# First stage of a hybrid attention layer: wider modulation pieces, early row squares, modulation by row block, weight sums on VectorE

**Profiler page.** The page is one execution under the profiler, slowest core; times in us unless marked ns, Lnnn a source line. Parts: engine busy times, 40 slices in busy tenths (PEclk is TensorE's granted clock), DMA queues, the critical chain, the costliest instruction groups (busy, mean ns, idle before and its releaser), DMA issues.

```text
span 1962.0 us, 35847 instructions
## 1 busy us (share of the span) xinstructions
PE 1753.9 (89%) x13807; PEld 1521.9 (78%) x13807; DVE 1097.7 (56%) x2155; ACT 662.4 (34%) x1359; POOL 238.6 (12%) x410
## 2 busy tenths in 40 slices
PE   5999989999689999999999999789966676779997
PEld 3888878888688878889999999577744443469997
DVE  5656576555442567444777746468748676143321
ACT  3555565445533222233222211044433332131110
POOL 4000020000001001342000000100030152620000
PEclk9999999999899999999999999869987887669999
DMA  9888786883323312465432332920036686662341
GB/s 249 227 225 224 213 212 181 222 234 115 88 77 105 104 60 83 126 189 171 127 92 76 105 90 66 338 94 1 2 101 212 197 270 198 196 203 74 125 132 46
DMA packets 299541, 286.99 MB, mean 146 GB/s; under 512 B 33701, under 2 KB 285078, under 8 KB 297693
## 3 DMA queue, kind: packets, MB, share of 16 engines
q1 hardware_dynamic: 280249, 226.52, 40.7%
q0 software_dynamic: 18752, 57.58, 8.9%
q10 hardware_dynamic: 370, 0.60, 0.1%
HBM read 268.28 MB, written 29.14 MB: 152 GB/s over the span
## 4 chain that ended last, share of the span: by engine, by line
PE 75%; DVE 6%; SPq 5%; DMA 5%; issue 4%; ACT 3%; POOL 0%; ACTq 0%; POOLq 0%; DVEq 0%
PE bank L1555 6%; PE bank L1557 6%; PE bank L1556 6%; PE bank L1348 4%; PE bank L1349 4%; PE bank L1350 4%; PE bank L1886 3%; PE bank L1888 3%; PE bank L1887 3%; PE bank L1596 3%; PE bank L1299 3%; PE bank L1328 3%; PE bank L1597 3%; PE bank L1598 3%; SPq L1067 2%
## 5 line engine op out<-in xcount | busy, mean ns | idle before, releaser
L1555 PE MATMUL bank<-h_lo,hw_hi 128*128 128x272 f32 x1024 | 304.8, 298 | 0.9 <-DVE hw_lo L2482 0.9
L1557 PE MATMUL bank<-h_hi,hw_hi 128*128 128x272 f32 x1024 | 296.2, 289 | 0.0
L1556 PE MATMUL bank<-h_hi,hw_lo 128*128 128x272 f32 x1024 | 294.8, 288 | 0.0
L1348 PE MATMUL bank<-w1hi,xl 128*128 128x256 f32 x768 | 231.5, 301 | 11.5 <-DVE hraw L2376 9.4
L1349 PE MATMUL bank<-w1lo,xh 128*128 128x256 f32 x768 | 219.4, 286 | 0.0
L1350 PE MATMUL bank<-w1hi,xh 128*128 128x256 f32 x768 | 218.9, 285 | 0.0
L1555 PEld LDWEIGHTS bank<-h_lo,hw_hi 128*128 128x128 f32 x1024 | 192.8, 188 | 9.6 <-issue 9.0
L1556 PEld LDWEIGHTS bank<-h_hi,hw_lo 128*128 128x128 f32 x1024 | 193.2, 189 | 1.5 <-issue 1.0
L1557 PEld LDWEIGHTS bank<-h_hi,hw_hi 128*128 128x128 f32 x1024 | 192.7, 188 | 0.0
L2324 DVE TENSOR_TENSOR xd<-bank,xd 128x256 f32<-128x256 f32 (+1 forms) x256 | 90.1, 414 | 144.7 <-ACT xd L1958 144.3
L1348 PEld LDWEIGHTS bank<-w1hi,xl 128*128 128x128 f32 x768 | 148.6, 193 | 24.7 <-issue 15.3
(11 more groups left out here) (420 smaller groups left out, 3693.6 us busy)
## 6 DMA issues: line engine op xcount, KB each, us to landing
wa<-in_w_ada_dram SPq DMA_DIRECT2D x96, 512.0 KB, 5.3
xnat<-in_cache_a_kv_dram SPq DMA_DIRECT2D x256, 128.0 KB, 4.6
hw_raw<-in_w_in_dram SPq DMA_DIRECT2D x64, 512.0 KB, 3.9
pw_raw<-in_w_in_dram SPq DMA_DIRECT2D x16, 1024.0 KB, 5.9
vr<-in_cache_a_kv_dram POOLq DMA_DIRECT2D x128, 128.0 KB, 4.0
kn<-in_cache_a_kv_dram SPq DMA_DIRECT2D x128, 128.0 KB, 2.2
wo<-in_w_out_dram SPq DMA_DIRECT2D x8, 2048.0 KB, 10.9
w1S<-in_a_cmp_w_dram SPq DMA_DIRECT2D x8, 1024.0 KB, 11.8
```

Source lines behind the costliest of these rows:

```text
L1348: mm(o, lo, wh, start=at, stop=False, skip_group_check=True)
L1555: mm(o, wh, hl[:, k, tc], start=(k == 0), stop=False)
L1556: mm(o, wl, hh[:, k, tc], start=False, stop=False)
L1557: last = mm(o, wh, hh[:, k, tc], start=False, stop=(k == KD - 1))
```

**Timings so far.**

| what | value |
|---|---|
| time, median of 3 runs | 1972.17 us (1967.79 to 1975.18) |
| profiled execution, its own time | 1963.67 us |
| its span | 1962.0 us |
| TensorE busy | 1753.9 us, 89% |
| VectorE, ScalarE, GpSimd busy | 1097.7, 662.4, 238.6 us |
| mean granted TensorE clock | 0.936 |

**Computes.**

```
mod = silu(c) @ w_ada + b_ada                      # 9 rows of c, w_ada is 2048 x 6144 (50 MB)
shift, scale, gate = split(mod, 3)
h = rms_norm(x, norm_g) * (1 + scale) + shift      # x: 512 + 32 rows of 2048
columns of (h @ w_in) -> heads A, B, C and their gates

# head A, per sample sequence (8), for k and v (2): 2048 cached rows, in 16 pages of 128
ch = rows.reshape(128 chunks, 16, 2 heads, 128)    # chunk c and chunk c + 1 form window c
hid = b1 + part0(ch + pe0)[c] + part1(ch + pe1)[c + 1]     # against w1 (4096 x 256)
kc, vc = gelu(hid) @ w2 + b2                       # 127 compressed rows per head
```

**Change tried.**

- Modulation pieces have 512 columns: 12 pieces of two items, each of eight matmuls over eight of the 16 row tiles. Two buffers `wa` of 1 MB hold one item; `load_ada` asks for the next item's pair when an item is done. The 24 items stand at the end of 24 positions (3 to 27, every second or third; 35 to 57, every second). `mpart` is one buffer of 512 columns, `ada_sum` has four matmuls.
- `sum_taps` moves from GpSimd to VectorE, ahead of `rest_of_taps`.
- The squares of x are taken early, in ten half rows (1024 columns) at positions 39, 41, ... 57, from a buffer `xq` of their own that GpSimd's queue fills during groups 8 to 12; the roots come in one step at position 58. x is loaded a second time for the turns; `load_x(0)` and `load_x(1)` stand ahead of group 13's result.
- ScalarE evacuates all 20 turns of x as plain copies of 128x512 (the last four 128x128), and `modulate` applies scale and shift afterwards on VectorE, 16 instructions of 128x512 and eight for the sample rows, ahead of group 15's `hraw`. The first projection job waits for each of the 16.
- Opening: seven small loads go to SP's queue, the first two quarters of w1 to ScalarE's; three of the five bias matmuls and their copies move behind the first row turns; some memsets move to position 5.

```diff
-        wa = [sb(f"wa{i}", P, AQ, at=(big0 + 8 * QW, wa_at)[i // 2] + i % 2 * 4 * AQ) for i in range(4)]
-        mpart = [sb(f"mpart{i}", P, CW, at=big0 + 8 * QW + 8 * AQ + 4 * CW * i) for i in range(2)]
+        AW = 512
+        AQ = KD // 4 * AW
+        wa = [sb(f"wa{i}", P, AQ, at=(big0 + 8 * QW, wa_at)[i]) for i in range(2)]
+        mpart = sb("mpart", P, AW, at=big0 + 8 * QW + 4 * AQ)
+        xq = sb("xq", P, D // 2, at=mask_at)
...
-        SQ_AT = {X0 - 1: 0, X0: 1, X0 + 2: 2, X0 + 3: 3}
+        SCALE_AT = {X0 - 1: 0, X0: 1, X0 + 2: 2}
+        SQ_AT = {39 + 2 * x: x for x in range(2 * (QT + 1))}
+        RSTD_AT = 58
-        ada_slots = [p for p in range(4, NPOS) if not PE1_AT[0] <= p <= PE1_AT[3] + 1][0:2 * NADA]
+        ada_slots = [3 + 9 * n // 4 for n in range(12)] + [35 + 2 * n for n in range(12)]
...
 (SP)
+            for o, i in small_loads[0][6:]:
+                sp.dma_start(o, i).then_inc(s_con, 16)
+            def load_ada(n, kh):
+                if (n, kh) == (0, 0):
+                    sp.wait_ge(b_ps, 5)
+                    sp.wait_ge(b_dma, 16)
+                else:
+                    sp.wait_ge(item_ps, step_of[("ada", n - (kh == 0), 1 - kh)] + 1)
+                for i in range(2):
+                    k0 = 8 * kh + 4 * i
+                    sp.dma_start(v3(wa[i], "p (k n) -> p k n", n=AW), wada[:, k0:k0 + 4, n * AW:(n + 1) * AW]).then_inc(wa_in[i], 16)
-            load_w1(0, 0)
...
-            for i in range(1, 4):
+            for i in range(2, 4):
                 load_w1(0, i)
...
 (GpSimd)
-            def sum_taps(kv, i):
-                pool.wait_ge(w1q_in[i], 16 * (kv + 1 + (i == 1)))
-                nc.gpsimd.tensor_tensor(w1S[i][:, 2048:3072], w1S[i][:, 0:1024], w1S[i][:, 1024:2048], ALU.add).then_inc(w1s_p, 1)
+            def load_half(x):
+                t, h = x // 2, x % 2
+                if x == 0:
+                    pool.wait_ge(item_ps, step_of[("total", 1, 0)] + 1)
+                else:
+                    pool.wait_ge(x_std, x)
+                src = xp[t] if t < QT else I["x_sample"].rearrange("b t d -> (b t) d")
+                pool.dma_start(xq[0:width(t), :], src[:, h * (D // 2):(h + 1) * (D // 2)]).then_inc(s_x[0], 16)
...
+                if g == 13:
+                    load_x(0)
+                    load_x(1)
                 pool.wait_ge(kc_ok, g + 1)
...
+                if DB <= g < DB + QT + 1:
+                    load_half(2 * (g - DB))
+                    load_half(2 * (g - DB) + 1)
                 if g == 13:
-                    for t in range(QT + 1):
+                    for t in range(2, QT + 1):
                         load_x(t)
...
 (TensorE)
-                    for k in range(4):
-                        last = mm(bank[6][32 * k:32 * k + 32, 0:CW], cpad[:, 32 * (4 * i + k):32 * (4 * i + k) + 32], ada_w[:, k, :],
-                                  start=(i == 0), stop=(i == 3), tile_position=(0, 32 * k))
+                    for k in range(8):
+                        if k % 4 == 0:
+                            pe.wait_ge(wa_in[k // 4], 16 * (2 * n + i + 1))
+                        r = 32 * (k % 4)
+                        last = mm(bank[6][r:r + 32, 0:AW], cpad[:, 32 * (8 * i + k):32 * (8 * i + k) + 32], v3(wa[k // 4], "p (k n) -> p k n", n=AW)[:, k % 4, :],
+                                  start=(i == 0 and k < 4), stop=(i == 1 and k >= 4), tile_position=(0, r))
...
-            bias_rows()
+            bias_rows(0)
+            bias_rows(1)
             step(0)
             row_turn(0)
             row_turn(1)
+            for n in range(2, 5):
+                bias_rows(n)
...
                     for k in range(KD):
+                        if j == 0:
+                            pe.wait_ge(h_ready, k + 1)
...
 (ScalarE)
-                mine.link(A(sqd[0:w, 0:D], xrow[t % 2][0:w, :], ACT.Square, accum_out=st[0:w, t:t + 1]))
+                act.wait_ge(s_x[0], 16 * (x + 1))
+                A(xq[0:w, :], xq[0:w, :], ACT.Square, accum_out=st[0:w, x:x + 1]).then_inc(x_std, 1)
...
-                for j in range(4):
-                    k = n % 4 * 4 + j
-                    last = A(o[:, j, :], i[:, j, :], ACT.Identity, scale=asc3[:, k, 0:1], bias=mod3[:, k, 0:1])
-                last.then_inc(x_ev, 1)
+                act.copy(o, i).then_inc(x_ev, 1)
...
 (VectorE)
+            def sum_taps(kv, i):
+                v.wait_ge(w1q_in[i], 16 * (kv + 1 + (i == 1)))
+                V.tensor_tensor(w1S[i][:, 2048:3072], w1S[i][:, 0:1024], w1S[i][:, 1024:2048], ALU.add).then_inc(w1s_p, 1)
...
+            def modulate():
+                v.wait_ge(x_ev, 4 * QT)
+                for k in range(KD):
+                    V.tensor_scalar(hT3[:, k, 0:T], hT3[:, k, 0:T], asc3[:, k, 0:1], mod3[:, k, 0:1], ALU.mult, ALU.add).then_inc(h_ready, 1)
+                v.wait_ge(x_ev, 4 * (QT + 1))
+                for q in range(4):
+                    o = hT3[:, 4 * q:4 * q + 4, T:TT].rearrange("p k (b t) -> p k b t", t=DT)
+                    link(V.tensor_tensor(o, o, asc3[:, 4 * q:4 * q + 4, 1:9].unsqueeze(3).broadcast_to([P, 4, DB, DT]), ALU.mult))
+                    V.tensor_tensor(o, o, mod3[:, 4 * q:4 * q + 4, 1:9].unsqueeze(3).broadcast_to([P, 4, DB, DT]), ALU.add).then_inc(h_ready, 1)
...
                     for m in steps_at.get((p, at), ()):
                         if steps[m][0] == "pe":
+                            sum_taps(steps[m][1], steps[m][2])
                             rest_of_taps(steps[m][1], steps[m][2])
...
+                    if p == NPOS - 1 and at < 2:
+                        scale_x(QT - 1 + at)
+                if p == NPOS - 1:
+                    modulate()
```

More of the change, by code:

```diff
@@ L779, in build @@
             if p == PE1_AT[3] + 1:
-                steps_at[(p, 2)] = [len(steps)]
+                steps_at.setdefault((p, 2), []).append(len(steps))
                 steps.append(("total", 1, 0))
         step_of = {x: n for n, x in enumerate(steps)}
-        taken = [n for n, x in enumerate(steps) if x[0] != "ada" or x[2] == 3]
+        taken = [n for n, x in enumerate(steps) if x[0] != "ada" or x[2] == 1]
         taken_before = [sum(m < n for m in taken) for n in range(len(steps))]
         ADA_END = ada_slots[-1]
-        assert len(step_of) == 10 + 4 * NADA and ADA_END < X0 - 3
-        def by_scalar(n):
-            return n < 4 * QT and n % 2 == 0
-        def x_taken(eng, n):
-            eng.wait_ge(x_ev if by_scalar(n) else h_ready, sum(by_scalar(m) == by_scalar(n) for m in range(n + 1)))
+        assert len(step_of) == 10 + 2 * NADA and ADA_END < X0 - 2 and ada_slots[11] < PE1_AT[0]
         def x_views(n):
@@ L979, in _ @@
             load_rows(1, 0, NPG)
-            for m in range(4):
-                load_ada(m)
+            load_ada(0, 0)
             for p in range(NPOS):
@@ L986, in _ @@
                     load_rows(g, (0, 6, 11)[x], (6, 5, 5)[x])
-                for at in (0, 2):
-                    for m in steps_at.get((p, at), ()):
-                        kind, n, kq = steps[m]
-                        if kind == "ada" and n + 1 < NADA:
-                            load_ada(4 * n + kq + 4)
+                for m in steps_at.get((p, 2), ()):
+                    kind, n, kh = steps[m]
+                    if kind == "ada" and 2 * n + kh + 1 < 2 * NADA:
+                        load_ada(n + kh, 1 - kh)
                 if 0 <= p - 4 * (DB - 1) < 4:
@@ L1281, in ada_sum @@
             def ada_sum(n):
-                pe.wait_ge(item_ev, taken.index(step_of[("ada", n, 3)]) + 1)
-                for j in range(2):
-                    last = mm(bank[7][:, (2 * n + j) * 9:(2 * n + j + 1) * 9], mpart[n % 2][:, j * P:(j + 1) * P],
+                pe.wait_ge(item_ev, taken.index(step_of[("ada", n, 1)]) + 1)
+                for j in range(4):
+                    last = mm(bank[7][:, (4 * n + j) * 9:(4 * n + j + 1) * 9], mpart[:, j * P:(j + 1) * P],
                               con[:, K_SEL:K_SEL + 9], start=True, stop=True)
@@ L1337, in taps @@
                     pe.wait_ge(hr_ok, g - 1)
+                elif part == 0 and l == 0 and g == 1:
+                    pe.wait_ge(b_ev, 5)
                 if part == 2 and l == 0 and g >= 1:
@@ L1579, in _ @@
                     if t == QT - 2:
+                        pe.wait_ge(hh_a, 1)
                         sample_rows(0)
@@ L1902, in end_phase @@
                 act.drain().then_inc(ph_act, 1)
-            for o, i in small_loads[0]:
+            for o, i in small_loads[0][0:6]:
                 act.dma_start(o, i).then_inc(s_con, 16)
+            act.dma_start(w1S[0][:, 0:8 * 256].rearrange("p (u h) -> p u h", h=256), w1[0][0]).then_inc(w1q_in[0], 16)
+            act.wait_ge(w1q_in[1], 16)
+            act.dma_start(w1S[1][:, 0:8 * 256].rearrange("p (u h) -> p u h", h=256), w1[0][1]).then_inc(w1q_in[1], 16)
             act.wait_ge(su_ev, 1)
@@ L2024, in _ @@
                     if at == 1 and p in SQ_AT:
```

(20 more changed lines are left out.)

132 lines of the change are left out of this document (42 added, 90 removed).

**Forecast.** TensorE was taken to bound the first stage (about 0 to 560 us). Terms -19.6 + 6 - 3 - 2 - 12 + 1 = -29.6 us gave 1942 us from the median of 1972.17; range for all 1919 to 1966.

**Effect.** The kernel now needs 1.6% less time.

The changed kernel takes 1940.08 us (median of 4 runs, 1936.59 to 1942.53), the one before 1973.22 us (4 runs beside it): a ratio of 0.9835, 95% interval 0.9809 to 0.9861. The forecast was 1942. The profiled execution took 1936.59 us, its span is 1934.9 us at a granted clock of 0.934; before, these were 1963.67 and 1962.0 us.

A forecast was written before the change was run, and what follows sets the result against it.

The forecast's parts named there:

- Modulation items: First stage: 24 items of 1.86 us plus losses and larger sums cost 61.6 in place of 81.3 us: -19.6.
- For an item between taps and a row turn I take 0.33: Loss assumed around each new modulation item on TensorE: 0.33 us, where 0.17 was read before the change.
- Loads: Modulation weights without a buffer ahead, in dense traffic: half a microsecond for each of 12 items, +6 us (0 to +20).
- the forecast's sign would turn at 12.8: The change turns slower once a pair of modulation weight loads takes more than 12.8 us.
- Weight sums: Weight change: VectorE's own sum of 1.2 us replaces two delays of 2.2 beside GpSimd: -3 us (-6 to 0).
- The opening: Start of the kernel: row turn kept at 26.6 us, VectorE's weight work ready earlier: -2 us (-8 to +2).
- The end: Last six positions: early squares and whole copies bring 55.95 to 42 us; -12 us (-17 to -4).
- The 2 us put back for a lower clock: Last six positions: of a gain of 14 us, 2 given back for the lower clock behind a wait.
- The tail: Behind the last tap: VectorE's modulation exposed, turn of the hidden sums about as late as before; +1 us (-3 to +6).
- Rival 1: Modulation weight pairs land late and each of 24 items waits; at 14 us a pair, 2001 us, slower; chance 0.08.
- rival 2: Gain stays small: loads +20, last positions only -4, behind the last tap +6; 1971 us; chance 0.14.
- rival 3: More comes: no load waits, start -8, last positions -14, clock kept; -47, 1925 us; chance 0.20.

The follow-up runs named there:

- m_mod: The kernel before with only the modulation items of 512 columns, their loads and their places: 1947.63 us, ratio 0.9870.
- u_fast: The changed kernel with the second half's twelve modulation items at every position (35 to 46) in place of every second: 1972.98 us, a single run.
- u_open: The changed kernel with the opening undone (weight loads on SyncE's queue, five bias products ahead of the first row turn): 1935.99 us, ratio 0.9831.
- v_all: The changed kernel with the old opening, bias copies moved behind the fourth kcb store, and the last hidden sums ahead of the modulation: 1938.18 us, ratio 0.9831.
- u_sum: The changed kernel with the weight sums back on GpSimd: 1941.57 us, ratio 0.9850.
- again: The changed kernel itself run and profiled once more, with no edit: 1942.47 us, ratio 0.9833.
- after: The changed kernel in its first profile, against the kernel before: median 1940.08 us, ratio 0.9835; profiled execution 1936.59 us.
- u_x: The changed kernel with the x part undone (x loaded once, squared and scaled in the last positions, evacuated with its modulation): 1948.01 us, ratio 0.9873.
- v_hraw: The changed kernel with VectorE's hidden sums of the last group ahead of the modulation of x: 1932.80 us, ratio 0.9799.
- v_late: The changed kernel with the 3.8 MB bias copies moved from the opening to behind the first stage: 1943.74 us, ratio 0.9856.
- v_best: The changed kernel with the old opening, last hidden sums ahead of the modulation, and bias copies in the long projection stage: 1930.11 us, ratio 0.9790.

**Why the prediction was right.**

The total was right within 2 us, and the main mechanism with it: a stage that TensorE bounds gets shorter by what TensorE is no longer given. That it was so close is in part luck, since the terms have errors of both signs: what the modulation and the end brought more, the opening and the tail took back. By the table the 32.9 us of the stage are 13.7 and 8.3 in the long stretches, 4.2 at the new weights and 15.1 at the end, less 4.8 in the opening and 3.6 in the tail.

- **Modulation items, -19.6:** too small; -22.8 by m_mod. The item was exact (1.85 us). The step that was mis-sized is "For an item between taps and a row turn I take 0.33". Four positions now: 26.94 - 22.14 bare - 2 x 1.85 - one sum of 0.91 = 0.19, so 0.10 an item, even below the 0.17 that the forecast read for before: 24 x 0.23 = 5.5 more won, and 12 x 0.16 = 1.9 lost since a sum costs 0.91 (349.60 to 350.51) and not 0.75.
- **Loads, +6:** this was half a microsecond for each of 12 items; no item but the first waits. The first takes 5.96 - 1.86 = 4.1 us too long in the profiled execution, nothing in the second execution of the same kernel, and 0 to 2.4 us in the seven other profiles with the copies in the opening. What little there is comes from the bias copies, which the forecast did not have in its sum: without them it is 0 in all four. Loads of the second half land in 5.1 to 11.8 us where 11.3 are there between two items, and the forecast's sign would turn at 12.8: closer than it looks, as u_fast shows.
- **Weight sums, -3:** at the new weights between nothing (m_mod against u_open and v_all) and -2.8 (u_sum). L2320 never exceeds 1.22 us, as announced.
- **The opening, -2:** wrong in sign and cause. Row turn 0 did not stay at 26.6 us but went to 28.72, waiting 8.4 us for page rows: the part of the working that said so (w1S's 1 MB beside the rows) was weighed and left out. Seven small loads also stand ahead of the rows on SP's queue now: the last page of the first group is asked for at 18.3 us and not at 15.1, and lands at 28.7 and not at 24.0. The sums and the new opening take away the same delay of VectorE's, the first tap comes 1.4 us earlier (36.21), and then page rows and the copies hold the positions up: position 6 stands 1.4 (again) or 4.8 us (after) later than before. Of this 0.5 is that one item of 1.85 us stands ahead of it where two of 0.74 stood. The Trainium skill's rule (DMA: Bandwidth & Descriptors, Issuing engines are not separate DMA queues), that another issuing engine saves issue time only, gave a term of 0 and was the better forecast; that the rows come later does not speak against it.
- **The end, -12:** -15.1, and -16.0 by u_x; announced 42 us for six positions, 41.03 from row turn to last tap. The 2 us put back for a lower clock did not come: the granted clock of the stretch is 1.00. The reason given was half wrong: the squares carry it, the whole copies only move 4.7 us behind the last tap.
- **The tail, +1:** right up to the turn of the hidden sums (12.42 us behind the last tap before, 12.47 after), though the modulation's instructions follow each other at 0.46 and not 0.38 us. Behind that turn 3.5 (after) to 4.4 us (again) were lost that the term does not have: "TensorE resumes at the lower clock" stood in the text without a price, and w2's matmuls take 1.97 us at that clock where they take 1.15 in v_hraw.

Rival 1 was rightly held small for these places of the items (no load took the 12.8 us that it needs, but for the first pair), rival 2 did not occur, and rival 3's sizes were reached in the end and the modulation but not in the opening.

**What to carry to other kernels.**

Sum a stage on its bounding engine item by item, and read the outcome there too: the long stretches, cut at the same instruction, repeated to 0.2 us where medians of runs could not tell 5. Two edits that take away the same wait don't add up, so try all four combinations before giving each its share. An edit that makes work ready earlier in an opening is worth nothing until the transfers behind it are looked at, and a large copy that nobody waits for is still paid by whoever loads beside it: here moving it was no gain by itself. What is put behind the last instruction of a bounding engine costs its length and the lower clock after it, so order it by who waits.

**What the runs showed of the hardware.**

- A DRAM to DRAM copy of 3.8 MB takes 18.9 to 20.2 us from issue to landing. 1 MB loads asked for just behind it land 19 to 26 us after issue: the first pair of wa, in place of 5.4 to 7.7, and a piece of pw_raw in v_late, 25.7 in place of 8.5. One group of hw_raw in v_best lands after 16.9 in place of 4.1, though the share of the DMA engines there is only 0.30 without the copy (v_hraw, 1012 to 1026).
- Traffic of page rows, 1 MB loads and results moved 268 to 277 GB/s over stretches of 27 to 109 us, at shares of 0.90 to 0.98, and 263 to 303 GB/s while a pair of 1 MB loads was under way (8 to 12 us).
- An idle TensorE of 6.2 us behind a busy stage went with a granted clock of 0.63 over the tail of 42 us, and one of 5.9 us with 0.72 (again, the same code); with the stall taken away it was 0.81 over 35 us in v_hraw and v_all, but 0.69 over 38 in v_best.
- ScalarE takes 0.457 us for 128x128 with scale and bias and 0.587 for a copy of 128x512, both out of PSUM: most of the small one does not depend on its size.
